# An adaLN Fourier-mixer and PEER network on one Trainium2 core: the opening of the first layer rearranged

**Profiler page.** The page is one execution under the profiler, slowest core; times in us unless marked ns, Lnnn a source line. Parts: engine busy times, 40 slices in busy tenths (PEclk is TensorE's granted clock), DMA queues, the critical chain, the costliest instruction groups (busy, mean ns, idle before and its releaser), DMA issues. The chain is left out here.

```text
span 3831.5 us, 37189 instructions
## 1 busy us (share of the span) xinstructions
PE 3301.9 (86%) x9616; PEld 1657.0 (43%) x9616; DVE 2771.6 (72%) x6369; ACT 1633.5 (43%) x4790; POOL 1562.8 (41%) x1355
## 2 busy tenths in 40 slices
PE   7878888888988988999999888988888888888886
PEld 3333433334544444455555456644333433433332
DVE  7877767767989888566665567677877767767765
ACT  3034444444555544443333325534445444444443
POOL 2254444444444444344444410044444444444443
PEclk9889999999999999999999989999999999999999
DMA  8489999999999999999999982099999999999997
GB/s 354 164 333 419 420 419 410 420 419 396 418 401 405 394 419 419 399 416 420 419 418 419 417 333 81 16 404 417 420 420 418 416 417 412 408 419 417 414 415 327
DMA packets 204053, 1463.08 MB, mean 382 GB/s; under 512 B 23224, under 2 KB 23736, under 8 KB 28480
## 3 DMA queue, kind: packets, MB, share of 16 engines
q0 software_dynamic: 191072, 1381.09, 87.7%
q1 hardware_dynamic: 12768, 79.62, 5.2%
HBM read 1458.52 MB, written 2.10 MB: 381 GB/s over the span
## 5 line engine op out<-in xcount | busy, mean ns | idle before, releaser
L1791 PE MATMUL ps<-arena 128*128 128x512 f32 x4888 | 2350.9, 620 | 448.4 <-ACT arena L1839 445.1
L1976 POOL DMA_INDIRECT arena<-experts,arena x1280 | 1489.5, 1164 | 1952.9 <-PE ps L1791 1593.9
L1872 DVE CUSTOM_DVE_ANT_0 arena<-arena 128x1024 f32<-128x1024 f32 x1280 | 1561.1, 1227 | 763.4 <-DMA arena<-experts,arena 745.4
L1791 PEld LDWEIGHTS ps<-arena 128*128 128x128 f32 x4888 | 898.6, 195 | 1706.8 <-ACT arena L1839 864.3
L1828 ACT ACTIVATE arena<-arena 128x1 f32<-128x1 f32 x1280 | 258.3, 202 | 1597.9 <-DVE arena L1872 1585.6
L1839 ACT ACTIVATE arena<-arena 128x128 f32<-128x128 f32 x1222 | 490.8, 402 | 91.1 <-PE ps L1791 4.7
L1832 ACT ACTIVATE arena<-arena 128x1 f32<-128x1 f32 x1280 | 377.1, 295 | 91.8 <-issue 4.9
L1500 PE MATMUL ps<-arena 128*128 128x256 f32 x1280 | 290.6, 380 | 1.1 <-ACT arena L1653 1.1
L1500 PEld LDWEIGHTS ps<-arena 128*128 128x128 f32 x1280 | 242.8, 191 | 61.3 <-issue 30.7
L876 PE MATMUL ps<-arena 128*128 128x256 f32 x1024 | 235.0, 384 | 7.5 <-PEq L1982 7.5
L876 PEld LDWEIGHTS ps<-arena 128*128 128x128 f32 x1024 | 197.5, 193 | 61.9 <-issue 37.6
(11 more groups left out here) (213 smaller groups left out, 2146.5 us busy)
## 6 DMA issues: line engine op xcount, KB each, us to landing
arena<-experts,arena POOLq DMA_INDIRECT x1280
arena<-diff_w_in SPq DMA_DIRECT2D x20, 1024.0 KB, 7.5
arena<-w_mod SPq DMA_DIRECT2D x16, 1024.0 KB, 7.3
arena<-w_late POOLq DMA_DIRECT2D x16, 1024.0 KB, 5.6
arena<-peer_wq SPq DMA_DIRECT2D x12, 1024.0 KB, 12.7
arena<-w_mod SPq DMA_DIRECT2D x4, 2048.0 KB, 21.7
arena<-w_early SPq DMA_DIRECT2D x8, 1024.0 KB, 9.4
arena<-b_mod POOLq DMA_DIRECT2D x12, 512.0 KB, 10.9
```

The costliest lines, as they stand in the source:

```text
L1791: last = nc.tensor.matmul(acc(t)[:, half * 512:(half + 1) * 512], diag[:, placed(n) % DIAGS, :], ring[:, slot_of(n), D + half * 512:D + (h ...
L1872: nc.vector.tensor_tensor_reduce(out=u_row, in0=u_row, in1=h_of(t), scale=1.0, scalar=0.0, op0=ALU.mult, op1=ALU.add, accum_out=dots[:, j: ...
L1976: nc.gpsimd.indirect_dma_start(out=ring[:, slot_of(n), :], out_offset=None, in_=experts, in_offset=bass.IndirectOffsetOnAxis(ap=idx_sb[:, ...
```

**Old kernel.**

- time, median of 3 runs: 3830.99 us (3826.47 to 3832.2)
- the profiled execution's own time: 3833.27 us
- its span: 3831.5 us
- granted TensorE clock, mean: 0.966
- PE busy: 3301.9 us, 86%
- DVE busy: 2771.6 us, 72%
- ACT busy: 1633.5 us, 43%
- POOL busy: 1562.8 us, 41%
- DMA: 1463.08 MB, mean 382 GB/s

**Reference program.**

```python
for i in range(DEPTH):
    mod_l = (jax.nn.silu(c) @ w_mod[i] + b_mod[i])[:, None, :]
    mod_c = (jax.nn.silu(c_ctx) @ w_mod[i] + b_mod[i])[None, None, :]
    # six parts of 1024: shift1, scale1, gain1, shift2, scale2, gain2
    hl = modulate(rmsnorm(xl, norm_g[i, 0]), sh1_l, sc1_l)      # hc likewise
    # i == 0: fft2(h in 8 groups of 128, over tokens and channels).real @ four_w_out
    # i == 1: differential attention
    xl = xl + ga1_l * yl                                        # xc likewise
    hl = modulate(rmsnorm(xl, norm_g[i, 1]), sh2_l, sc2_l)
    xl = xl + ga2_l * peer_ffn(hl)                              # layer 0: 512 + 256 tokens, layer 1: 512
return rmsnorm(xl, final_g)

def peer_ffn(h, w_q, keys, u, v):   # 8 heads, top 16 of 16384 experts each
    q = h @ w_q                     # scores against 2 x 128 keys, two top-16s, top 16 of their sums
    act = gelu(einsum('tkd,td->tk', u[expert], h))
    return einsum('tk,tkd->td', gate * act, v[expert])
```

**Modification.**

- The output weights (`low`, `high`) are folded to sum and difference by VectorE (`fourier_fold`), no longer by GpSimd, and are loaded by SP's queue ahead of most of the late chunks.
- Late chunk 4 is a product on TensorE (`late_product`), its two rows copied by ScalarE and spread by TensorE with a row of the identity; VectorE sums seven chunks. The first half chunk is summed ahead of the transform's coefficients.
- ScalarE copies both products of an item to SBUF (`item_out`); VectorE makes sum, difference, gain and addition to X (`fourier_first`, `fourier_item`). GpSimd's `fourier_rest` is gone. The mirror rows ("specials") are an item of their own, the third of seven.
- Four items of the projection come after the first tile's key product on TensorE, where two did; the second tile's first keys and two items are taken by VectorE inside the first unit of the gather loop.
- The arena is laid out anew, with another order of the ring's slots, and the weights of the second layer that go into freed slots are taken in the order of the slots' release.

```diff
@@ -181,6 +185,13 @@
...
+    PE_CHUNK = 4
+    SUMMED = [j for j in range(LATE) if j != PE_CHUNK]
+    def late_chunk(i, q):
+        return SUMMED[q // 2] if i == 0 else q // 2
     def late_place(i, ch, s):
         kind, half = ch // 2, ch % 2
         if kind == 2:
...
@@ -297,10 +306,17 @@
...
         n = f"m{i}_late_"
-        pe.wait_ge(sem(n + "sum"), j + 1)
-        wait(pe, n + "read", j)
+        if i == 0 and j == PE_CHUNK:
+            pe.wait_ge(sem("m0_late_row"), 1)
+        else:
+            pe.wait_ge(sem(n + "sum"), j + (0 if i == 0 and j > PE_CHUNK else 1))
+        wait(pe, n + "read", j if i else (0, 1, 2, 0, 3, 4, 5, 7)[j])
         for s in range(late_streams(i)):
-            last = nc.tensor.matmul(late_bank(i, j, s), late_ones(i), late_acc(i, j, s), start=True, stop=True)
+            if i == 0 and j == PE_CHUNK:
+                last = nc.tensor.matmul(late_bank(i, j, s), f_ident[0:2, s:s + 1].to_broadcast([2, P]), f_late_row,
+                                        start=True, stop=True)
+            else:
+                last = nc.tensor.matmul(late_bank(i, j, s), late_ones(i), late_acc(i, j, s), start=True, stop=True)
         last.then_inc(sem(n + "spread"), 1)
...
@@ -331,7 +347,9 @@
...
     PAIRS = ((0, 3), (1, 2), (4, 5))
-    ITEMS = [(0, 0), (0, 1), (1, 0), (2, 0), (1, 1), (2, 1)]
+    MIRROR = 2
+    ITEMS = [(0, 0), (0, 1), None, (1, 0), (2, 0), (1, 1), (2, 1)]
+    f_late_row = at(F_LATE_ROW_AT, 512)[0:2, :]
     SPECIAL = {0: 0, 2: 32}
     YC, YS = at(F_YC_AT, 4, 3 * P), at(F_YS_AT, 4, 3 * P)
     f_c64, f_sp64 = at(F_C64_AT, 3 * P)[0:GROUPS, :], at(F_SP64_AT, 64)[0:GROUPS, :]
...
@@ -411,49 +436,33 @@
...
         sp.dma_start(at(F_DFT_G_AT, 399), dft_g).then_inc(sem("dft_in"), 16)
-        late_load(sp, 0, 0, 2 * (LATE - 2))
-    def fourier_pool(pool):
...
+        late_load(sp, 0, 0, 3)
         for half in range(2):
+            sp.wait_ge(sem("m0_product"), half + 1)
             for part, place in enumerate((f_low(half), f_high(half))):
                 o = 4096 * half + 2048 * part
-                pool.dma_start(place, four_w[:, o:o + 2048]).then_inc(sem(f"wout_in{half}"), 16)
-        pool.dma_start(f_w64, four_w64).then_inc(sem("wout_in1"), 16)
+                sp.dma_start(place, four_w[:, o:o + 2048]).then_inc(sem(f"wout_in{half}"), 16)
+        late_load(sp, 0, 3, 2 * (LATE - 3))
+    def fourier_pool(pool):
+        pool.wait_ge(sem("m0_late_used"), 1)
+        late_tables(pool, 0)
+        pool.wait_ge(sem("m0_product"), EARLY)
+        pool.dma_start(f_w64, four_w64).then_inc(sem("w64_in"), 16)
         pool.wait_ge(sem("f_norm"), 2)
         for pair in range(3):
             pool.dma_start(X[:, 2 * pair:2 * pair + 2, :], xt[:, NT + 2 * pair:NT + 2 * pair + 2, :]
                            ).then_inc(sem("x_again"), 16)
+        pool.wait_ge(sem("f_token"), GROUPS)
         for half in range(2):
-            pool.wait_ge(sem(f"wout_in{half}"), 32 + 16 * half)
-            nc.gpsimd.tensor_tensor(f_sum(half), f_low(half), f_high(half), ALU.add)
-            pool.drain()
-            nc.gpsimd.tensor_tensor(f_high(half), f_low(half), f_high(half), ALU.subtract).then_inc(sem("f_fold"), 1)
+            pool.dma_start(at(F_LATE_PE_AT[half], 2048), w_mod0[EARLY + PE_CHUNK][:, 2048 * half:2048 * half + 2048]
+                           ).then_inc(sem("m0_late_pe"), 16)
...
         nc.gpsimd.memset(YS[:, :, 0:1], 0.0)
-        nc.gpsimd.memset(YS[:, :, 256 + SPECIAL[2]:256 + SPECIAL[2] + 1], 0.0).then_inc(sem("f_fold"), 1)
-    def fourier_rest(pool, i):
...
+        nc.gpsimd.memset(YS[:, :, 256 + SPECIAL[2]:256 + SPECIAL[2] + 1], 0.0).then_inc(sem("f_zero"), 1)
...
@@ -501,18 +510,23 @@
...
-    def even_out(act, i):
+    def item_out(act, i):
         act.wait_ge(sem("f_out"), i + 1)
-        wait(act, "f_out_read", i - 1)
-        nc.scalar.copy(f_even(i), f_even_ps(i)).then_inc(sem("f_even"), 1)
-    def special_out(act):
...
+        wait(act, "f_parted", i - 2 if i > MIRROR else 0)
+        nc.scalar.copy(f_even(i), f_even_ps(i))
+        nc.scalar.copy(f_odd(i), f_odd_ps(i)).then_inc(sem("f_evict"), 1)
+    def mirror_out(act):
+        act.wait_ge(sem("f_out"), MIRROR + 1)
+        nc.scalar.copy(f_extra[:, 0:512], f_even_ps(MIRROR)[0:64, :])
+        nc.scalar.copy(f_extra[:, 512:D], f_odd_ps(MIRROR)[0:64, :]).then_inc(sem("f_evict"), 1)
+    def late_row_out(act):
+        act.wait_ge(sem("m0_late_product"), 1)
+        nc.scalar.copy(f_late_row, bank(4)[0:2, :]).then_inc(sem("m0_late_row"), 1)
...
@@ -574,51 +589,71 @@
...
         dve.drain().then_inc(sem("f_coef"), 1)
-        for j in range(LATE - 3):
+        late_sum(dve, 0, 1)
+        late_sum(dve, 0, 2)
+        late_sum(dve, 0, 3)
+        for half in range(2):
+            fourier_fold(dve, half)
+        late_out(dve, 0, 0)
+        for j in range(2, 4):
             late_sum(dve, 0, 2 * j)
             late_sum(dve, 0, 2 * j + 1)
-            if j >= 1:
-                late_out(dve, 0, j - 1)
+            late_out(dve, 0, j - 1)
+        late_sum(dve, 0, 8)
+        for i in range(2):
+            fourier_first(dve, i)
+        late_out(dve, 0, 3)
+        late_sum(dve, 0, 9)
+        late_out(dve, 0, 4)
+        late_out(dve, 0, 5)
         dve.drain()
-        for i in range(2):
-            fourier_parts(dve, i)
...
+    def fourier_fold(dve, half):
+        dve.wait_ge(sem(f"wout_in{half}"), 32)
+        if half == 0:
+            dve.wait_ge(sem("m0_product"), EARLY - 1)
+        nc.vector.tensor_tensor(f_sum(half), f_low(half), f_high(half), ALU.add)
         dve.drain()
-    def fourier_parts(dve, i):
...
-    def fourier_special(dve, i):
...
+        nc.vector.tensor_tensor(f_high(half), f_low(half), f_high(half), ALU.subtract)
+        dve.drain().then_inc(sem("f_fold"), 1)
...
             dve.wait_ge(sem("x_again"), 48)
-        nc.vector.tensor_tensor(f_plus(i), f_plus(i), f_gain(i), ALU.mult)
+        dve.wait_ge(sem("f_evict"), i + 1)
+        nc.vector.tensor_tensor(f_plus, f_even(i), f_odd(i), ALU.add)
+        nc.vector.tensor_tensor(f_minus(i), f_even(i), f_odd(i), ALU.subtract).then_inc(sem("f_parted"), 1)
         dve.drain()
-        nc.vector.tensor_tensor(X[:, 0, f_half(i)], X[:, 0, f_half(i)], f_plus(i), ALU.add).then_inc(sem("f_first"), 1)
+        nc.vector.tensor_tensor(f_plus, f_plus, f_gain(i), ALU.mult)
         dve.drain()
+        nc.vector.tensor_tensor(X[:, 0, f_half(i)], X[:, 0, f_half(i)], f_plus, ALU.add).then_inc(sem("f_first"), 1)
+        dve.drain()
+    def fourier_item(dve, i):
+        pair = ITEMS[i][0]
+        dve.wait_ge(sem("f_evict"), i + 1 if i > MIRROR else MIRROR + 1)
+        both = [f_minus(i)]
+        if i > MIRROR:
+            nc.vector.tensor_tensor(f_plus, f_even(i), f_odd(i), ALU.add)
+            dve.drain()
+            nc.vector.tensor_tensor(f_minus(i), f_even(i), f_odd(i), ALU.subtract)
+            dve.drain()
+            both = [f_plus, f_minus(i)]
+        if pair in SPECIAL:
+            p = SPECIAL[pair]
+            nc.vector.tensor_copy(f_minus(i)[p:p + 1, :], f_extra[p:p + 1, f_half(i)])
+            dve.drain()
+        for a in both:
+            nc.vector.tensor_tensor(a, a, f_gain(i), ALU.mult)
+        dve.drain()
+        for t, a in zip(PAIRS[pair][2 - len(both):], both):
+            nc.vector.tensor_tensor(X[:, t, f_half(i)], X[:, t, f_half(i)], a, ALU.add)
+        last = dve.drain()
+        if i > MIRROR:
+            last.then_inc(sem("f_parted"), 1)
...
@@ -705,30 +740,38 @@
...
-        pair, half = ITEMS[i]
-        mine = slice(pair * P, (pair + 1) * P)
         if i == 0:
             pe.wait_ge(sem("f_chan_out"), 4)
-            pe.wait_ge(sem("wout_in1"), 48)
-            pe.wait_ge(sem("f_fold"), 3)
...
+            pe.wait_ge(sem("w64_in"), 16)
+            pe.wait_ge(sem("f_fold"), 2)
+            pe.wait_ge(sem("f_zero"), 1)
+        wait(pe, "f_evict", i - 1)
+        if i == MIRROR:
+            even_product(pe, f_even_ps(i)[0:64, :], f_spec, f_sp64, 0)
+            last = even_product(pe, f_odd_ps(i)[0:64, :], f_spec, f_sp64, 1)
+        else:
+            pair, half = ITEMS[i]
+            mine = slice(pair * P, (pair + 1) * P)
+            even_product(pe, f_even_ps(i), YC[:, :, mine], f_c64[:, mine], half)
+            odd = f_high(half).rearrange("p (q n) -> p q n", n=512)
+            for q in range(4):
+                last = nc.tensor.matmul(f_odd_ps(i), YS[:, q, mine], odd[:, q, :], start=(q == 0), stop=(q == 3))
         last.then_inc(sem("f_out"), 1)
+    def late_product(pe):
+        pe.wait_ge(sem("m0_late_pe"), 32)
+        pe.wait_ge(sem("m0_late_read"), 3)
+        for k in range(KD):
+            w = at(F_LATE_PE_AT[k // 4], KD // 2, 512)
+            last = nc.tensor.matmul(bank(4)[0:2, :], silu_c[:, k, :], w[:, k % 4, :], start=(k == 0), stop=(k == KD - 1))
+        last.then_inc(sem("m0_late_product"), 1)
...
```

(158 more changed lines are left out.)

36 lines of the change are left out of this document (6 added, 30 removed).

**Effect.** The edit saved 0.57% of the run time.

The changed kernel takes 3806.95 us (median, 3806.6 to 3808.19), the kernel before in the same comparison 3829.04 us: ratio 0.9943, 95% interval 0.9925 to 0.996, that is 22.1 us less.

What follows compares the result with a forecast made beforehand. The prediction took the DMA engines as the bound once gathers run steadily. With the ninth gather 25 us earlier and part given back, 16 us of idle time go, plus a microsecond or two: 3815 us, between 3802 and 3830.

Steps and rivals of the forecast that it cites:

- the ninth gather stood behind GpSimd's additions: On GpSimd before the change: the ninth gather waits until 220.3 us behind GpSimd's own additions.
- The bound is idle DMA time ahead of the steady stream of gathers: Across the opening: bytes stay the same, so the gain is DMA idle time removed before steady gathers, 16 us expected.
- The first tile's norm and the first gather come 16 to 20 us earlier, near 158 us: Opening on VectorE and GpSimd: norm from 156.2 us and first gather from 176.1 us both move some 16 to 20 us earlier.
- The forecast's own terms: VectorE before the first norm: gains of 12, 10 and 6 us, less 12 us for the folds.
- The chunk moved to TensorE: VectorE ahead of the first norm: one chunk of 16 instructions leaves, gaining some 12 us.
- The folds on VectorE: VectorE ahead of the first norm: four instructions of 2048 columns, at no more than four times 0.74 us, cost 12 us.
- What GpSimd's folds had cost VectorE: VectorE's late chunk sums: without GpSimd's sums, two or three chunks gain 4 us each, 10 us together.
- TensorE's units start near 190 us and the ninth gather near 195, 25 us earlier: Start of the gather loop: TensorE's units begin near 190 us, the ninth gather near 195, 25 us earlier than before.
- Of that, 9 us are given back, and 16 us remain: Gathers after the ninth: slots come free at VectorE's pace, not in a burst, leaving 16 us of idle time gone.
- The order of the slots' release brings a microsecond or two at the layer's end: At the layer's end: the slots' release order adds a microsecond or two to the gain.

**Why the prediction was right, and which terms were off.**

The change made the kernel 22.1 us faster, 3829.04 to 3806.95 us, for one main reason: GpSimd no longer does arithmetic ahead of the gathers of expert rows and between them. With the items' multiplications and additions put back on GpSimd alone the kernel took 3828.73 us, so that next to nothing of the gain was left; with the folds of the output weights put back alone it took 3818.74 us, 11.8 us more. The two overlap, as both lengthen the same chain, and are not to be added; the first contains some waiting for buffers as well.

That arithmetic cost time in two ways. While a GpSimd addition with two inputs ran, VectorE's sums stood: 14 of them took 14.6 us beside one fold, 10.4 us without. And between two steps of its arithmetic GpSimd waits in a `drain`, an instruction that holds the second step until the first is done. In the traces the second step starts only 0.3 to 1.0 us after the transfers that GpSimd had issued before have landed, too. With the folds put back, their second instruction waited so 26.2 us, until GpSimd's own loads of X had landed, and TensorE's first item of the projection started 13.0 us later; with the additions between the gathers, GpSimd waited 5.3 and 6.8 us for the gathers ahead and, with the arithmetic, issued no new one for 11.4 and 12.9 us. The forecast had the first way, and of the second only that the ninth gather stood behind GpSimd's additions. That the `drain` waits for landings is read from when these waits end; no run left it out.

- *The bound is idle DMA time ahead of the steady stream of gathers.* It held. From 157 to 240 us the DMA engines idle 36.7 us before and 11.5 us after, a difference of 25.2 us where the spans differ by 25.1. With GpSimd's additions, its folds, or the chunk on VectorE put back alone, 23.5, 11.4 and 3.1 us more idle than in the changed kernel, and 21.8, 11.8 and 2.0 us were lost. With all gathers held until the projection's products were done, the first gather went out 22.9 us later and the ninth 1.3 us later, 10.7 us more idle arose and only 6.0 us were lost: neither gather's time alone sets the end, and as a measure idle time was not exact there.
- *The first tile's norm and the first gather come 16 to 20 us earlier, near 158 us.* Measured: the norm 20.1 us, the first gather 18.3 us, at 157.85 us. The forecast's own terms add up to 16 us, and they were off and made up for each other, which is luck. The chunk moved to TensorE was put at 12 us and is one of 11.3 us; summed by VectorE again it cost only 2.0 us of time and 3.1 us of the first gather's, since the changed kernel's VectorE waits 7.7 us at that place for TensorE's second item, a wait the forecast had not seen. The folds on VectorE were put at no more than 12 us and took 9.2 (four times 2.29). What GpSimd's folds had cost VectorE was put at 10 us, and was about 15.5: two runs of 14 sums took 14.6 us each in place of 10.4, and a pair of multiplications waited behind two folds, 7.95 us in place of 0.88. GpSimd's additions had cost it another 2.6 us just ahead of the norm's end. So moving the folds alone, forecast as a loss of 2 us, is a gain: in the kernel before it saved 4.8 us, and the first gather came 6.7 us earlier.
- *TensorE's units start near 190 us and the ninth gather near 195, 25 us earlier.* Measured: 187.6 us, and 190.2 us, 30.1 us earlier. In the kernel before, GpSimd stood in a `drain` for 8.8 us behind the first four gathers, with VectorE idle for 9.4 us waiting for the addition, and for 7.3 us behind the next four.
- *Of that, 9 us are given back, and 16 us remain.* This is the term of the sum that was mis-sized: some 5 us were given back. Slots do come free at VectorE's pace, and the lead falls from 30.1 us at the ninth gather to 22.0 at the 25th, but it is 24.8 us at the 65th. That pace was nearly enough: between 181 and 220 us 13 gathers go out where 4 did, and the DMA share is 0.93 and 0.96, before SP's weight loads start at 215.0 us.
- *The order of the slots' release brings a microsecond or two at the layer's end.* Wrong in sign. In the changed kernel the first load of layer 1's weights goes into the first freed slot, where it went into the fourth before, and these loads take bandwidth from the last gathers of layer 0, whose dot products come 5 us apart where each gather alone takes 2.5. With the first load bound to the fourth release again, the kernel took 3802.56 us, 4.4 us less.

The outcome lies within the range, on its fast side. The bound was right, and so was that GpSimd's arithmetic holds up VectorE and the gathers; the size of what is given back, the sign of the release order, TensorE's items as the path that VectorE waits for, and the `drain` were not: 22 us where 16 were forecast.

On the exclusion of the two engines the Trainium skill, page "SBUF — State Buffer", section "Who interferes with whom", says that a VectorE instruction with two SBUF inputs contends with a GpSimd instruction that reads SBUF, and that the one that issues later blocks fully. The traces agree: beside one GpSimd fold of 4.53 us VectorE's 14 two-input sums took 4.2 us longer, nearly the fold's whole time. It does not account for GpSimd's wait of 26.2 us, in which VectorE was idle for 4.4 us. The same skill, page "GPSIMD Engine Reference", section "Engine selection", puts an elementwise operation of two inputs on GpSimd at about twice VectorE's time; here the fold took 4.5 to 4.9 us there and 2.29 us on VectorE.

**What to carry to other kernels.**

Work is free on an engine only if that engine's queue has nothing the bottleneck waits for, and if it doesn't shut out the busy engine: here 9 us of arithmetic on a full VectorE were cheaper than 19 us on an idle GpSimd. If such a queue issues transfers too, look at where its `drain` instructions stand: a wait without a visible releaser may be for the queue's own transfers, and loads that come just ahead of the arithmetic would then better go out on another queue, which no run here tried. Before crediting work taken off a busy engine, look for the wait that opens in its place: of a chunk of 11 us, 2 us counted. And a prefetch that starts as early as its buffer allows can delay the transfers that the critical path is still waiting for.

**What the runs showed of the hardware.**

- VectorE stands while GpSimd adds: 14 sums of 128x512 took 14.6 us beside a fold of 4.53 us and 10.4 us without, and a pair of VectorE multiplications with one SBUF input each took 6.21 us, not 0.88, beside one of 4.54 us.
- With 1 MB gathers and plain loads of 1 MB in flight together, gathers that landed every 2.5 us alone landed 5.0 us apart (dot products at 2192.8, 2197.8 and 2202.8 us).
